# Expert stage: 17 instead of 16 half rows in each odd step up to the 32nd, and a reordered end

**Trace summary.** How to read it: one execution, slowest core, us unless ns; L and a number is a source line. 1 busy time by engine, 2 the same in 40 slices (tenths; PEclk the granted TensorE clock), 3 DMA queues, 4 the chain that set the end, 5 groups by cost and what they waited for, 6 DMA issues and landing times. The chain is left out here.

```text
span 2941.3 us, 45872 instructions
## 1 busy us (share of the span) xinstructions
PE 2860.4 (97%) x13568; PEld 2332.9 (79%) x13568; DVE 2317.7 (79%) x4966; ACT 1529.0 (52%) x2175; POOL 1794.7 (61%) x1700
## 2 busy tenths in 40 slices
PE   8999789999999999999999999999999999999996
PEld 5788656878888888887878888888888888888885
DVE  6633365645578788888539999999999999999998
ACT  5210454232333323323237777777777777777775
POOL 0002354120677777887757777777777777777775
PEclk9999999999999999999999999999999999999998
DMA  7710670223333333324458899999988888888987
GB/s 278 232 46 28 251 286 4 90 105 134 115 115 111 111 122 122 118 92 145 141 198 318 311 316 318 324 318 321 314 319 314 308 312 320 313 311 310 320 314 234
DMA packets 245892, 643.93 MB, mean 219 GB/s; under 512 B 56128, under 2 KB 58784, under 8 KB 244640
## 3 DMA queue, kind: packets, MB, share of 16 engines
q1 hardware_dynamic: 137568, 367.40, 34.9%
q0 software_dynamic: 108224, 275.35, 28.2%
HBM read 566.34 MB, written 75.76 MB: 218 GB/s over the span
## 5 line engine op out<-in xcount | busy, mean ns | idle before, releaser
L2499 ACT ACTIVATE ex_prod<-ex_ring,ex_present 128x512 f32<-128x512 f32 x1024 | 694.2, 687 | 286.2 <-DVE total L2582 281.9
L2582 DVE TENSOR_TENSOR total<-total,ex_prod 128x512 f32<-128x512 f32 x1016 | 668.8, 678 | 22.1 <-ACT ex_prod L2499 22.1
L2012 POOL DMA_INDIRECT gate_scratch<-ro_dense_gate,ro_dense_place x512 | 572.0, 1117 | 162.9 <-issue 154.5
L2398 POOL DMA_INDIRECT ex_ring<-peer_v_dram,sp_row x512 | 521.7, 1019 | 197.9 <-issue 126.2
L2393 POOL DMA_INDIRECT ex_pick<-act_scratch,sp_place x512 | 510.2, 997 | 175.9 <-issue 156.7
L2448 PE MATMUL ex_dots<-h_hi_b,px_uhi 128*128 128x512 f32 x1024 | 398.4, 389 | 2.5 <-PEq L1969 2.5
L1816 PE MATMUL ra_dots<-h_hi_a,px_uhi 128*128 128x512 f32 x1024 | 399.7, 390 | 0.0
L1816 PE MATMUL ra_dots<-h_lo_a,px_uhi 128*128 128x512 f32 x1024 | 398.5, 389 | 0.0
L2448 PE MATMUL ex_dots<-h_lo_b,px_uhi 128*128 128x512 f32 x1024 | 398.4, 389 | 0.0
L1805 DVE SCALAR_TENSOR_TENSOR px_ulo<-px_uhi,px_u 128x512 fp32r<-128x512 f32 x256 | 179.7, 744 | 196.5 <-ACT px_uhi L1798 192.0
L1828 ACT ACTIVATE ra_act<-ra_dots 128x512 f32<-128x512 f32 x128 | 76.6, 598 | 476.8 <-PE ra_dots L1820 476.8
(11 more groups left out here) (368 smaller groups left out, 5225.6 us busy)
## 6 DMA issues: line engine op xcount, KB each, us to landing
px_u<-peer_u_dram SPq DMA_DIRECT2D x256, 512.0 KB, 5.4
px_v<-peer_v_dram SPq DMA_DIRECT2D x128, 512.0 KB, 7.4
gate_scratch<-clear_zeros SPq DMA_DIRECT2D x16, 2048.0 KB, 18.7
act_scratch<-ra_act SPq DMA_DIRECT2D x128, 256.0 KB, 2.1
ex_g<-gate_scratch SPq DMA_DIRECT2D x128, 256.0 KB
w_in_raw<-w_ada_dram SPq DMA_DIRECT2D x64, 256.0 KB, 3.7
ro_raw<-w_peer_q_dram SPq DMA_DIRECT2D x8, 1024.0 KB
gate_scratch<-ro_dense_gate,ro_dense_place POOLq DMA_INDIRECT x512
```

Source lines behind the costliest of these rows:

```text
L2012: nc.gpsimd.indirect_dma_start(elements, bass.IndirectOffsetOnAxis(ap=places[:, i:i + 1], axis=0), dense_gate[:, t, q:q + 1], None).then_i ...
L2398: nc.gpsimd.indirect_dma_start(ring[:, i], None, rows, bass.IndirectOffsetOnAxis(ap=which[:, RING * s + i:RING * s + i + 1], axis=0)).then ...
L2499: nc.scalar.activation(prod[:, h], ring[:, i, h * HALF:(h + 1) * HALF], ACT.Copy, scale=present[:, b, i:i + 1]).then_inc(prod_ready, 1)
L2582: nc.vector.tensor_tensor(total[:, t, at], total[:, t, at], prod[:, h], ALU.add).then_inc(row_added, 1)
```

**Old kernel.**

- median of 3 runs: 2942.17 us (2941.59 to 2945.85)
- profiled execution: 2943.12 us, span 2941.3 us
- TensorE busy: 2860.4 us, 97%
- VectorE busy: 2317.7 us, 79%
- ScalarE busy: 1529.0 us, 52%
- GpSimd busy: 1794.7 us, 61%

**Computes.**

```python
def peer_block(hb, w_q, keys, u, v):
    # 8 heads pick 16 of 16384 experts each, for every token: idx and softmaxed scores g
    ...
    act = jax.nn.gelu(jnp.einsum('thkd,td->thk', u[idx], hb, preferred_element_type=F32), approximate=False)
    return jnp.einsum('thk,thkd->td', (g * act).astype(v.dtype), v[idx])
# x = x + gate2 * peer_block(...)
```

**Modification.** Steps 1 to 31 each begin with as many half rows as their number requires: an odd one takes 17, an even one 16, so that from step 32 on a step carries its own group. Steps 2 to 31 are written out instead of running in the loop. The weights of the next group are formed within the current group (before its half row 11) instead of at the start of a step. Behind the last step, TensorE makes the two held sums first and then the six others; VectorE finishes tile NA first and the other dense parts between the adds. GpSimd gates three of the sparse tiles instead of two, and does so ahead of its dense tile.

```diff
-        ON_POOL = NA // 2
+        ON_POOL = NA - 1
+        CAUGHT_UP, EARLY = 4 * PER, 5
+
+        def half_rows(s, c):
+            if isinstance(s, int):
+                def before(n):
+                    return 0 if n < 1 else 2 * PER * (n - 1) + (n // 2 if n < CAUGHT_UP else 2 * PER)
+
+                first, end = before(s), before(s + 1)
+                middle = min(first + PER, end)
+                return [(q // (2 * PER), q % (2 * PER)) for q in (range(first, middle), range(middle, end))[c]]
+            return [(s, j) for j in range(PER * c, PER * (c + 1))]
...
-        dense_parts = [(t, slice(0, D)) for t in range(first_dense + 1, NT - 1)] + [(NA, slice(0, D))] \
+        dense_parts = [(NA, slice(0, D))] + [(t, slice(0, D)) for t in range(first_dense + 1, NT - 1)] \
             + [(NT - 1, at) for at in halves]
...
-            with eng.Fori(1, ST // 2 - 1) as pair:
+            for s in range(2, CAUGHT_UP):
+                stage(s, s % 2, False, False)
+            with eng.Fori(CAUGHT_UP // 2, ST // 2 - 1) as pair:
...
                 run(pe, stage)
-                for part in range(2):
-                    outputs(ST - 1, 1, part, False, True)
+                pe.wait_ge(wlo_ready, 2 * ST)
+                pe.wait_ge(vlo_ready, 2 * ST)
+                for part in range(HELD):
+                    product(held[:, part], 1, part, False, True).then_inc(held_ready, 1)
+                for n in range(ADDED):
+                    pe.wait_ge(y_added, ADDED * (ST - 1) + n - 1)
+                    product(y[:, n % 2], 1, HELD + n, True, True).then_inc(y_ready, 1)
...
                 run(act, stage)
-                for j in range(2 * PER):
-                    multiply(ST - 1, 1, j, False)
...
-                    def rows(c, a, z):
-                        if not opening:
-                            for j in range(PER * c + a, PER * c + z):
-                                add_row(s - 1, j, first)
+                    def rows(c, a, z=None):
+                        for group, j in half_rows(s, c)[a:z]:
+                            if j == 2 * PER - EARLY:
+                                if not isinstance(group, int):
+                                    weigh_picks(s + 1, 1 - b, s // 2 + b)
+                                elif group + 1 < ST:
+                                    weigh_picks(group + 1, (group + 1) % 2, (group + 1) // 2)
+                            add_row(group, j)
...
-                weigh_picks(ST - 1, 1, ST // 2 - 1)
-                for j in range(2 * PER):
-                    add_row(ST - 1, j, False)
-                    if j % 2 and j // 2 < ADDED:
-                        add(ST - 1, j // 2, False)
+                def finish_next():
+                    done.append(dense_parts[len(done)])
+                    finish(len(done) - 1, *done[-1])
+
+                done = []
                 dve.wait_ge(row_added, 2 * PICKS)
                 for t in range(ON_POOL, NA):
                     nc.vector.tensor_tensor(total[:, t], total[:, t], k.gate2[:], ALU.mult).then_inc(sparse_gated, 1)
                 dve.wait_ge(held_ready, HELD * ST)
-                dve.wait_ge(y_added, ADDED * ST)
-                for i, (t, at) in enumerate(dense_parts):
-                    finish(i, t, at)
+                finish_next()
+                for n in range(ADDED):
+                    add(ST - 1, n, False)
+                    if n >= 3:
+                        dve.wait_ge(y_added, ADDED * (ST - 1) + n + 1)
+                        finish_next()
```

More of the change, by code:

```diff
@@ L2421, in add_to_result @@
                     pool.dma_start(result[t * P:(t + 1) * P, :], total[:, t], accum_op=ALU.add).then_inc(added, 16)
[L2423 to L2429, removed]
                 for t in range(ON_POOL):
@@ L2432, in _ @@
                     nc.gpsimd.tensor_tensor(total[:, t], total[:, t], k.gate2[:], ALU.mult).then_inc(pool_gated, 1)
-                    pool.wait_ge(pool_gated, t + 2)
+                    pool.wait_ge(pool_gated, t + 1)
                     add_to_result(t)
@@ L2437, in _ @@
                     add_to_result(t)
+                pool.wait_ge(y_added, ADDED * (ST - 1) + 2)
+                nc.gpsimd.tensor_tensor(total[:, first_dense], total[:, first_dense], k.gate2[:],
+                                        ALU.mult).then_inc(pool_gated, 1)
+                pool.wait_ge(pool_gated, ON_POOL + 1)
+                pool.wait_ge(x1_in[0], 16)
+                nc.gpsimd.tensor_tensor(total[:, first_dense], total[:, first_dense], x1_of(first_dense),
+                                        ALU.add).then_inc(pool_result, 1)
                 pool.wait_ge(added, 16 * NA)
@@ L2490, in split_u, with multiply @@
                     stream.high_u(act, c, turn)
-                def multiply(s, b, j, first):
+                def multiply(s, b, j):
                     i, h = j // 2, j % 2
@@ L2496, in multiply @@
                     act.wait_ge(pick_weighted, s + 1)
-                    if not first or j >= 2:
+                    if not isinstance(s, int) or 2 * PER * s + j >= 2:
                         act.wait_ge(row_added, 2 * PER * s + j - 1)
@@ L2505, in stage, with products @@
                 def stage(s, b, first, last):
-                    opening = first and b == 0
-                    def products(c, a, z):
-                        if not opening:
-                            for j in range(PER * c + a, PER * c + z):
-                                multiply(s - 1, 1 - b, j, first)
+                    def products(c, a, z=None):
+                        for group, j in half_rows(s, c)[a:z]:
+                            multiply(group, group % 2 if isinstance(group, int) else b, j)
                     for c in range(2):
@@ L2528, in stage @@
                         nc.scalar.activation(whi[:, b, c], dots[:, c], ACT.Copy).then_inc(whi_ready, 1)
-                        products(c, 0 if first else 2, 8)
+                        products(c, 0 if first else 2)
                 run(act, stage)
-                for j in range(2 * PER):
-                    multiply(ST - 1, 1, j, False)
             @block.vector
@@ L2568, in weigh_picks, with add_row @@
                 def weigh_picks(s, b, turn):
-                    at = bass.ds(PER * s, PER)
+                    at = slice(PER * s, PER * (s + 1)) if isinstance(s, int) else bass.ds(PER * s, PER)
                     dve.wait_ge(pick_in[b], 16 * PER * turn + 16 * PER)
                     nc.vector.tensor_tensor(present[:, b], weights[:, at], gates[:, at], ALU.mult).then_inc(pick_weighted, 1)
-                def add_row(s, j, first):
+                def add_row(s, j):
                     t, h = j // 2 % NA, j % 2
@@ L2577, in add_row @@
                     dve.wait_ge(prod_ready, 2 * PER * s + j + 1)
-                    if first and j < 2 * NA:
+                    if isinstance(s, int) and 2 * PER * s + j < 2 * NA:
                         nc.vector.tensor_copy(total[:, t, at], prod[:, h]).then_inc(row_added, 1)
@@ L2586, in stage @@
                     opening = first and b == 0
-                    if not opening:
-                        weigh_picks(s - 1, 1 - b, s // 2 - 1 + b)
-                    def rows(c, a, z):
-                        if not opening:
-                            for j in range(PER * c + a, PER * c + z):
-                                add_row(s - 1, j, first)
+                    if first and not opening:
+                        weigh_picks(0, 0, 0)
+                    def rows(c, a, z=None):
+                        for group, j in half_rows(s, c)[a:z]:
+                            if j == 2 * PER - EARLY:
[4 more added lines that the diff above has]
+                            add_row(group, j)
                     def sums(n):
@@ L2610, in stage @@
                             sums(3 * c + 2)
-                            rows(c, 0, 8)
+                            rows(c, 0)
                             continue
@@ L2623, in stage @@
                         sums(3 * c + 2)
-                        rows(c, 5, 8)
+                        rows(c, 5)
                 run(dve, stage)
```

**Outcome.** About level: a run takes 0.46% more time than it did.

| | before | after |
|---|---|---|
| median | 2942.44 us of 4 runs (2941.59 to 2945.85) | 2957.47 us of 4 runs (2955.63 to 2961.32) |
| ratio | | 1.0046, 95% interval 1.0034 to 1.0059 |
| profiled execution | 2943.12 us, span 2941.3 us | 2956.97 us, span 2955.1 us |

The kernel became slower by 15.0 us; 2931 us was predicted. A second set of runs of the same two kernels, beside each other on one chip, gave 2953.82 us against 2945.37 us, ratio 1.0034 (1.0022 to 1.0046), so 8.5 us. Both intervals lie above 1.

What follows compares the result with a forecast made beforehand. TensorE was taken to set the pace where work was added, so only the end would change: 10.6 + 1.2 - 1.5 + 1.5 - 0.5, or 11.3 us saved, giving 2931 us, range 2926 to 2939.

Steps and rivals of the forecast that it cites:

- The end: After the last chunk: moving half rows out, a third GpSimd gate and earlier transfers were to save 11.3 us in sum.
- The chain has slack: ScalarE stands 0.54 us before the Gelu.: Expert stage, each chunk: the ScalarE and VectorE chain was said to have slack, ScalarE waiting 0.54 us for TensorE.
- A ninth half row uses the slack and pushes 0.1 us on, at worst 1.6 us in all.: Sixteen expert-stage chunks: an extra 0.6 us half row should cost nothing, at worst 0.1 us each, 1.6 us.
- The way to a slower time that the prediction named first: Expert stage: the extra half row's delay reaches TensorE through a late y buffer, 1 us in 30 steps, 2961 us; slower 0.07.
- The written-out steps bring more code to fetch, which stays hidden.: The 30 written-out steps: more code to fetch, expected to stay hidden; stopping TensorE was part of the slower case.
- The gathers keep their ring and their lead.: Expert stage: the gathers of rows were to keep their ring and their lead; no size given.
- 10.6 + 1.2 - 1.5: End: 10.6 us of half rows gone, 1.2 us of gating to GpSimd, 1 to 2 us back as VectorE meets TensorE.
- another 0.5 us: End: a last 0.5 us subtracted in the sum, with no term named for it.
- instead of 1.5: End: GpSimd's accumulating transfers start earlier, so the 7.8 us after VectorE's last instruction shrink by 1 or 2 us.

**Why the prediction was wrong.**

**The main cause.** In the expert stage VectorE and ScalarE, which hand half rows to each other, form a chain that is as tight as TensorE: alone it needs 10.81 us for a chunk (half a step), TensorE 10.88 us. The change put work and slower hand-offs into it, a chunk took 11.0 us and with a ninth half row, which every fourth chunk has, 11.6 us, and TensorE waited for the two y buffers, which VectorE's adds set free (61 times, 28.6 us). The 61 chunks concerned took 684.8 us instead of 662.8, 22.0 us more. The end gained 11.9 us, the loop behind the written-out steps 1.4 us. With 0.5 us won in the first chunks the net is 8.1 us in one profile of the changed kernel, 8.0 in the other, and 8.5 us between medians in a second set of runs of the two kernels. In the first set, with 15.0 us between medians, the profile of the changed kernel had lost 5.6 us before the stage began, in the other profile of the same program 2.7; whether all of that is scatter is open.

**"The chain has slack: ScalarE stands 0.54 us before the Gelu."** This step failed. It took the idle time of one engine of a chain for the slack of the chain. In those 0.54 us VectorE was making `ex_vlo` and did not need the Gelu yet; in its own schedule of a chunk it waited 0.06 us, for an output product of TensorE. The trace of before shows the true figure at the start of the loop, where the chain was behind: 24 chunks in a row took 10.81 to 10.82 us each, and only behind them the pace came up to TensorE's 10.88. The slack was 0.07 us a chunk.

**"A ninth half row uses the slack and pushes 0.1 us on, at worst 1.6 us in all."** Wrong for the same reason. A chunk with nine took 11.62 us, its neighbours 11.02: 0.60 us each, 9.6 us over 16. The size of the half row (0.6 us) was right, the room for it was not there: the four chunks from one ninth half row to the next offer 4 x 0.07, or 0.28 us, in the loop, and none once they are written out. Made 8 columns wide instead of 512, the ninth half rows brought those chunks down to 11.20 us and the kernel's median from 2953.8 to 2950.1 us. The way to a slower time that the prediction named first, a late y buffer, is what happened; its figure of 2961 us came from 1 us in each of 30 steps, against 22.0 us measured, and was given a chance of 0.07.

**"The written-out steps bring more code to fetch, which stays hidden."** Fetches that stop TensorE did not show: every idle stretch of TensorE in these steps ends with an add of VectorE. But the written-out steps were not free. Written out and otherwise unchanged, the kernel took 2952.4 us against 2944.8, with chunks of 10.97 us. Written out on ScalarE alone it took 2945.8 us, and only ScalarE's answer to VectorE came later (VectorE's gap 0.24 instead of 0.16 us); on VectorE alone 2945.8 us, and only VectorE's answer to ScalarE (0.36 instead of 0.29 us). So it is a matter of each waiting engine's own program.
**What the forecast did not look at.** The weights of the next group moved into the row of half rows: the small instruction for them, `ex_present`, now takes 0.08 us of VectorE's schedule in every second chunk, where it had been in a gap before. In the loop after the change chunks alternate between 10.82 and 10.89 us, 10.855 on average, so that the chain won back 1.4 us on TensorE's 10.88 in 63 chunks and never caught up. The shares of the 22.0 us are then: written-out steps 6.8, shown by a run of their own; ninth half rows 9.6; the 45 chunks with eight half rows at 11.03 on average instead of 10.97, 2.9, by subtraction and without a run of their own. The remaining 2.7 us lie in early chunks that have a ninth half row (the first of them took 13.65 us, with eight half rows 11.62 in the kernel that only had its steps written out).

**"The gathers keep their ring and their lead."** Not at the start. In that chunk of 13.65 us ScalarE stood 1.31 us for a gathered row, and 14 chunks later VectorE stood 1.18 us for picks; in a second profile of the same program VectorE stood 0.69, 0.37 and 0.70 us for picks. The kernel before had one such wait in these steps, of 0.14 us. How much of the 2.7 us these waits are was not tested; they are small beside the 22.0.

**The end.** Its gain was put at 11.3 us and was 11.9, but of other parts. From the start of the last chunk to VectorE's last instruction it took 6.6 us less (36.9 to 30.3), not the 10.3 that the sum gives (10.6 + 1.2 - 1.5; another 0.5 us was taken off without a reason): it waits 4.3 us for output products, where 1 to 2 were expected. TensorE had stood still for 4.3 us ahead of them, and from 2940 to 2945 us it made 12 matmuls at a granted clock of 0.50, that is 1.2 GHz. The time from VectorE's last instruction to the end of the span fell from 7.8 to 2.5 us, by 5.3 instead of 1.5. Before, the last accumulating transfer landed 4.1 us after VectorE's last instruction, and the last store took 7.3 us to land; after, it landed 4.3 us ahead of that instruction, and the last store took 2.0 us. That the transfers held up the store is argued from these times. So the total came out close by luck: one term fell short by 3.7 us, another went beyond by 3.8. The old loop with this end, and the last group of picks left out, took 2935.5 us against 2944.8, and 12.2 us less from the start of the last chunk on. So the end is worth 9 to 12 us, and the catching up cost more than that.

**What to carry to other kernels.**

When two engines hand work to each other, count the slack of the pair, from start to start through a whole period on the busiest engine; the idle time of the other one is no measure of it. A stretch where the chain is behind and runs at its own pace (here the start of the loop) shows the figure directly. Work moved out of an end into 16 steps must fit 16 times: 0.6 us in every fourth chunk does not fit into 0.07 us of room a chunk.

Write out steps only after pricing the hand-offs, one engine's program at a time, above all where a chain misses the pace by a few hundredths of a microsecond. Steps that a kernel already has written out, at the start or the end of a loop, show that price in the trace before the change.

**What the runs showed of the hardware that was not expected.**

- The same wait costs more in written-out code than in a register loop: 0.08 us at ScalarE for VectorE (0.24 instead of 0.16 us of gap), 0.07 us at VectorE for ScalarE (0.36 instead of 0.29 us). It adds up: 10.81 us a chunk in the loop, 10.97 with both written out.
- In the written-out steps the wait that ends last sits on a separate semaphore instruction, and the computing instruction starts 0.066 us (VectorE, 57 chunks) or 0.084 us (ScalarE, 285 multiplies) after it. In the loop it sits on the computing instruction.
- A VectorE add and ScalarE multiply of 8 columns instead of 512 still lengthened the chunk by some 0.2 us (11.20 against 11.01 us), a third of the full 0.6 us.
